# The first chunk's head inside the last projections, and state-only turns without end-of-turn waits and dummies

### What does this kernel compute?

```python
xn = _rmsnorm(x, g_mix_pre)
proj = jnp.einsum('btd,de->bte', xn, w_in)
mixed = (ps + (ps_prev - ps) * mu_shift).astype(f32)
...
log_w = -jax.nn.softplus(-(decay_bias + jnp.tanh(xw) @ w_decay_up)) - 0.5
decay = jnp.exp(-jnp.exp(log_w))
a = jax.nn.sigmoid(iclr_bias + xa @ w_iclr_up)
kk = heads(k * k_k)
kk = kk / jnp.maximum(jnp.sqrt(jnp.sum(kk * kk, axis=-1, keepdims=True)), 1e-12)
k = k * (1.0 + (a - 1.0) * k_a)
...
def step(s, inp):
    r_t, w_t, k_t, v_t, kk_t, a_t = inp
    sa = jnp.einsum('bhvk,bhk->bhv', s, -kk_t)
    s = (s * w_t[:, :, None, :] + sa[..., None] * (kk_t * a_t)[:, :, None, :]
         + v_t[..., None] * k_t[:, :, None, :])
    return s, jnp.einsum('bhvk,bhk->bhv', s, r_t)
```

### What does the change do?

The head of chunk 0 moves from the start of phase B into the last ten jobs of phase A's last group; its constants are loaded behind the first ten weight slabs at the start of phase A, its tiles share one region with the raw input and with later phases, and it takes the two PSUM banks that the row sums had. At the start of phase B stay the cumulative decays, the exponentials and the scaled keys of chunk 0. In turns 2 to 13 GpSimd and the DMA queue's engine no longer wait for all engines' end of the turn before, the three dummy matmuls in front of those turns are left out, and the correction of the third group writes to a bank of its own, so that it doesn't wait for the sum of the first group to be taken. The diff, cut:

```diff
+XPART = KB * WIDTH
+NEARLY_IN = 10
...
+        self.space = self.sb("space", [P, 3 * XPART + 2900])
+        self.pD = self.ps("pD", [P, 2, 512])
+        self.used = 4 * RB * P + H * P
...
+        self.S = {x: self.sem(x) for x in "hbs mhs tws kq sq tw ss z tz ld ssc rn rb rt kn a tha f ic km".split()}
+    def take(self, n):
+        self.used += n
+        return self.space[:, self.used - n:self.used]
+    def work(self, i):
+        return self.space[:, i * RB * P:(i + 1) * RB * P].rearrange("p (b t) -> p b t", b=RB)
...
+            for dst, name in ((first.kk, "kk"), (first.ka, "ka"), (first.bicl, "bicl"), (first.hsel, "hsel"), (first.wdec, "wdec"),
+                              (first.trip, "trip"), (first.mask, "mask"), (first.lvl, "lvl"), (first.w1, "w1")):
+                sp.dma_start(dst, io[name]).then_inc(first.first_in, 16)
+            sp.dma_start(first.wiclr[64:P], io["wiclr"]).then_inc(first.first_in, 16)
...
+                if j == job0(NG - 1) + 4:
+                    sp.wait_ge(ss_done, done(NG - 1))
+                    for b in range(2):
+                        sp.wait_ge(stored[b], landed(n_stored(NST - 2 + (NST - 2 + b) % 2) - 1))
+                    sp.dma_start(fm[:, STATE[0]:19], dr["fm"][:, STATE[0]:19, 0:P]).then_inc(first.f_in, 16)
...
+            pool.memset(first.mhalf, -0.5).then_inc(S["mhs"], 1)
+            pool.wait_ge(first.first_in, landed(NEARLY_IN - 1))
+            pool.wait_ge(first.f_in, landed(0))
+            pool.wait_ge(proj_done, done(used(0) - 1))
+            pool.tensor_tensor(kn, fm[:, RB:2 * RB], first.kk[:, :, None].broadcast_to([P, RB, P]), ALU.mult).then_inc(S["kq"], 1)
+            pool.wait_ge(S["kq"], done(0))
+            pool.tensor_tensor(sq, kn, kn, ALU.mult).then_inc(S["sq"], 1)
+            pool.wait_ge(S["ssc"], done(0))
+            pool.wait_ge(S["mhs"], done(0))
+            pool.tensor_tensor(rn[:, 1], rn[:, 0], first.mhalf, ALU.pow).then_inc(S["rn"], 1)
+            pool.wait_ge(S["f"], done(0))
+            pool.tensor_tensor(km, km, fm[:, RB:2 * RB], ALU.mult).then_inc(S["km"], 1)
...
+            def head_in():
+                act.wait_ge(first.first_in, landed(NEARLY_IN - 1))
+                act.activation(first.hbicl, first.bicl, ACT.Copy, scale=0.5).then_inc(S["hbs"], 1)
+                act.activation(first.hka, first.ka, ACT.Copy, scale=0.5).then_inc(S["hbs"], 1)
+                act.activation(first.cka, first.ka, ACT.Copy, scale=-0.5, bias=1.0).then_inc(S["hbs"], 1)
+                act.wait_ge(first.f_in, landed(0))
+                act.activation(tw[0:64], fm[0:64, 18], ACT.Tanh).then_inc(S["tw"], 1)
+            def head_decay():
+                act.wait_ge(proj_done, done(used(0) - 1))
+                act.wait_ge(S["z"], done(0))
+                act.activation(ld.rearrange("p (c k) -> p c k", c=2), pD[:, :, 0:384], ACT.Tanh, scale=0.5).then_inc(S["tz"], 1)
+            def head_rates():
+                act.wait_ge(S["a"], done(0))
+                act.wait_ge(S["hbs"], done(2))
+                for b in range(RB):
+                    ins = act.activation(ic[:, b], pD[:, b // 3, b % 3 * P:b % 3 * P + P], ACT.Tanh, scale=0.5, bias=first.hbicl[:, b:b + 1])
+                ins.then_inc(S["tha"], 1)
+                act.wait_ge(S["tha"], done(0))
+                for b in range(RB):
+                    ins = act.activation(km[:, b], ic[:, b], ACT.Identity, scale=first.hka[:, b:b + 1], bias=first.cka[:, b:b + 1])
+                ins.then_inc(S["f"], 1)
+                act.wait_ge(S["f"], done(0))
+                act.activation(ic, ic, ACT.Copy, scale=0.5, bias=0.5).then_inc(S["ic"], 1)
             for j in range(used(0), len(JOBS)):
                 s, i = JOBS[j][0], j - used(0)
+                if j == last_job - 9:
+                    head_in()
+                if j == last_job - 6:
+                    head_decay()
+                if j == last_job - 3:
+                    head_rates()
...
+            def decays():
+                dve.wait_ge(S["tz"], done(0))
+                dve.tensor_scalar(ld, ld, LOGW / 2, LOGW / 2, ALU.mult, ALU.add).then_inc(S["ld"], 1)
+                dve.tensor_scalar(rn[:, 0], pD[:, 0, 384:384 + H], 1e-24, None, ALU.max).then_inc(S["ssc"], 1)
+            def inverse_norms():
+                dve.wait_ge(S["rn"], done(0))
+                dve.tensor_copy(be.rearrange("p b t -> p (b t)").rearrange("p (h d) -> p h d", h=H),
+                                rn[:, 1, :, None].broadcast_to([P, H, HD])).then_inc(S["rb"], 1)
+            def unit_keys():
+                dve.wait_ge(S["rt"], done(0))
+                for c in range(2):
+                    pv = pD[:, c, 0:384].rearrange("p (b t) -> p b t", b=3)
+                    kv = kn[:, 3 * c:3 * c + 3]
+                    ins = dve.scalar_tensor_tensor(kv, kv, -1.0, pv, ALU.mult, ALU.mult)
+                ins.then_inc(S["kn"], 1)
...
+                if j == last_job - 6:
+                    decays()
+                if j == last_job - 4:
+                    inverse_norms()
+                if j == last_job - 1:
+                    unit_keys()
...
+            def head_sums():
+                pe.wait_ge(first.first_in, landed(NEARLY_IN - 1))
+                pe.wait_ge(row_kept, done(NG - 1))
+                pe.wait_ge(ms_done, done(NG - 1))
+                pe.wait_ge(S["sq"], done(0))
+                for b in range(RB):
+                    mm = pe.matmul(pD[:, 0, 384 + 2 * b:386 + 2 * b], sq[:, b], first.hsel, start=True, stop=True)
+                mm.then_inc(S["ss"], 1)
+                pe.wait_ge(S["tws"], done(1))
+                pe.wait_ge(S["tw"], done(0))
+                for c in range(2):
+                    mm = pe.matmul(pD[:, c, 0:384], tw, first.wdec[:, 384 * c:384 * c + 384], start=True, stop=True)
+                mm.then_inc(S["z"], 1)
+            def head_rates():
+                pe.wait_ge(first.f_in, landed(0))
+                pe.wait_ge(S["ssc"], done(0))
+                for b in range(RB):
+                    mm = pe.matmul(pD[:, b // 3, b % 3 * P:b % 3 * P + P], first.wiclr[64:P, b * P:b * P + P], fm[64:P, 18], start=True, stop=True)
+                mm.then_inc(S["a"], 1)
+            def spread_norms():
+                pe.wait_ge(cons, landed(2))
+                pe.wait_ge(S["rb"], done(0))
+                pe.wait_ge(S["tha"], done(0))
+                for b in range(RB):
+                    mm = pe.transpose(pD[:, b // 3, b % 3 * P:b % 3 * P + P], be[:, b], ident)
+                mm.then_inc(S["rt"], 1)
...
+                if j == last_job - 7:
+                    head_sums()
+                if j == last_job - 4:
+                    head_rates()
+                if j == last_job - 1:
+                    spread_norms()
...
+        correction = lambda g, n: bank(pC, g, n) if g < 2 else bank(pB, 1, n)
...
+        linked = lambda t: 1 < t < NPRE
+        LINKED = ("pe", "act", "dve", "pool", "sp",)
...
         def begin(eng, me, t):
             for e, s in turn.items():
-                if e != me and t:
+                if e != me and t and not (linked(t) and me in LINKED):
                     eng.wait_ge(s, done(t - 1))
...
-        FIRST = (("kk", kk), ("ka", ka), ("bicl", bicl), ("hsel", hsel), ("ident", ident), ("wdec", wdec), ("trip", trip))
-        CONSTS = (("w1", w1), ("mask", mask), ("lvl", lvl), ("tris", tris), ("wgate", wgate), ("lnw", lnw), ("lnb", lnb), ("rk", rk),
+        CONSTS = (("tris", tris), ("wgate", wgate), ("lnw", lnw), ("lnb", lnb), ("rk", rk),
                   ("pmap", pmap), ("pscale", pscale), ("cnt0", cnt0), ("cnt1", cnt1))
-        NFIRST, NCONST = len(FIRST) + 1, len(CONSTS)
+        NCONST = len(CONSTS)
...
-                    key_squares(0)
-                    key_norms(0)
-                    keys(0)
+                    scaled_keys(0)
...
+                scaled_keys(t)
+            def scaled_keys(t):
+                n = size(t)
...
-                    head_in(0)
-                    head_decay(0)
-                    head(0)
+                    exponentials(0)
...
+            def exponentials(t):
+                n, u = size(t), t % 2
+                wd = n + 1
+                act.wait_ge(S["sn"], done(t - 2))
+                act.wait_ge(S["c"], done(t))
+                for decays, sign, sem in ((ep, 1.0, "ep"), (em, -1.0, "em")):
+                    for c in range(2):
+                        sums = pA[:, c, 0:3 * (P + 1)].rearrange("p (b w) -> p b w", b=3)[:, :, 0:wd]
+                        ins = act.activation(decays[:, u, 3 * c:3 * c + 3, 0:wd], sums, ACT.Exp, scale=sign)
+                    ins.then_inc(S[sem], 1)
...
-                    head(0)
-                    inverse_norms(0)
-                    unit_keys(0)
...
-                        dve.tensor_tensor(tt[0:n, u, hs, 0:n], tt16[0:n, hs, 0:n], bank(pC, g % 2, n), ALU.add).then_inc(S["ttf"], 1)
```

(94 more changed lines are left out.)

85 lines of the change are left out of this document (34 added, 51 removed).

### What did one profiled run look like?

How to read it: one execution, slowest core, us unless ns; L and a number is a source line. 1 busy time by engine, 2 the same in 40 slices (tenths; PEclk the granted TensorE clock), 3 DMA queues, 4 the chain that set the end, 5 groups by cost and what they waited for, 6 DMA issues and landing times. The chain is left out here.

```text
span 1565.9 us, 34157 instructions; the slowest of 8 cores (1544.3 to 1565.9 us)
## 1 busy us (share of the span) xinstructions
PE 1360.1 (87%) x14185; PEld 1226.3 (78%) x14185; DVE 1011.9 (65%) x1986; ACT 671.4 (43%) x1268; POOL 407.1 (26%) x313
## 2 busy tenths in 40 slices
PE   5989999999947888888888888888887879899996
PEld 5979999999936776777667777777675659799996
DVE  4655555689237877777777787777656337577742
ACT  4210110132235656556665565566435214454531
POOL 1100000066213334333433344333243420200001
PEclk8979999999968999999999999999988759899998
DMA  5621221245330000000000000010000037265650
GB/s 165 189 79 51 84 69 48 74 129 177 104 107 19 23 24 23 24 23 20 6 24 23 24 24 24 24 35 11 30 8 1 8 118 231 84 203 182 211 167 28
DMA packets 81591, 113.40 MB, mean 72 GB/s; under 512 B 13536, under 2 KB 65120, under 8 KB 81440
## 3 DMA queue, kind: packets, MB, share of 16 engines
q1 hardware_dynamic: 81440, 111.23, 22.9%
HBM read 92.60 MB, written 18.61 MB: 71 GB/s over the span
## 5 line engine op out<-in xcount | busy, mean ns | idle before, releaser
L63 PE MATMUL a_pp<-a_xh,a_wh 128*128 128x384 f32 (+2 forms) x824 | 267.1, 324 | 15.2 <-DVE a_wl L182 10.6
L64 PE MATMUL a_pp<-a_xl,a_wh 128*128 128x384 f32 (+2 forms) x824 | 265.1, 322 | 0.0
L65 PE MATMUL a_pp<-a_xh,a_wl 128*128 128x384 f32 (+2 forms) x824 | 265.0, 322 | 0.0
L992 DVE TENSOR_TENSOR b_x<-b_pB,b_lvl 128x512 f16<-128x512 f32 (+1 forms) x246 | 157.8, 673 | 59.1 <-PE b_pB L1358 58.4
L63 PEld LDWEIGHTS a_pp<-a_xh,a_wh 128*128 128x128 f32 x824 | 161.6, 196 | 17.2 <-issue 11.6
L64 PEld LDWEIGHTS a_pp<-a_xl,a_wh 128*128 128x128 f32 x824 | 161.4, 196 | 0.0
L65 PEld LDWEIGHTS a_pp<-a_xh,a_wl 128*128 128x128 f32 x824 | 161.3, 196 | 0.0
L1616 DVE TENSOR_TENSOR c_wl<-k_masked,c_wh 128x1024 fp32r<-128x1024 f32 (+1 forms) x76 | 99.3, 1308 | 42.4 <-ACT c_wh L1573 40.5
L1358 PE MATMUL b_pB<-b_t,b_ph 128*128 128x128 f16 (+1 forms) x984 | 95.3, 220 | 34.8 <-DVE b_x L992 11.5
L1573 ACT ACTIVATE c_wh<-k_masked 128x1024 fp32r<-128x1024 f32 (+1 forms) x76 | 85.5, 1128 | 82.1 <-PE c_pb L65 33.2
L1358 PEld LDWEIGHTS b_pB<-b_t,b_ph 128*128 128x128 f16 (+1 forms) x984 | 59.6, 97 | 65.9 <-ACT b_t L823 28.3
(11 more groups left out here) (293 smaller groups left out, 3712.5 us busy)
## 6 DMA issues: line engine op xcount, KB each, us to landing
k_masked<-in_w_ffn_in SPq DMA_DIRECT2D x44, 512.0 KB, 4.6
a_wraw<-in_w_in SPq DMA_DIRECT2D x38, 512.0 KB, 4.7
b_fm<-s_fm SPq DMA_DIRECT2D x14, 832.0 KB, 5.0
k_masked<-in_w_ffn_out SPq DMA_DIRECT2D x16, 704.0 KB, 4.2
s_fm<-a_out SPq DMA_DIRECT2D x52, 192.0 KB, 1.9
a_xraw<-in_xT SPq DMA_DIRECT2D x16, 384.0 KB, 5.9
s_fm<-a_out SPq DMA_DIRECT2D x33, 128.0 KB, 1.7
k_masked<-in_w_branch SPq DMA_DIRECT2D x8, 512.0 KB, 6.2
```

Source lines behind the costliest of these rows:

```text
L63: pe.matmul(out, lhs[0], rhs[0], start=first, stop=False)
L64: pe.matmul(out, lhs[0], rhs[1], start=False, stop=False)
L65: return pe.matmul(out, lhs[1], rhs[0], start=False, stop=last)
L992: dve.tensor_tensor(x16[0:n, hs, 0:n], bank(pB, g % 2, n), lb, ALU.mult).then_inc(S["xm"], 1)
```

### How long did it take before?

| | before |
|---|---|
| time, median of 3 (lowest, highest) | 1567.55 us (1564.34, 1631.92) |
| profiled execution, its own time | 1567.81 us |
| span of its slowest core (core 6) | 1565.9 us |
| spans of the 8 cores | 1544.3 to 1565.9 us |
| granted TensorE clock, mean of core 6 | 0.931 of full speed |
| TensorE busy (matmul) | 1360.1 us, 87% |
| VectorE / ScalarE / GpSimd busy | 1011.9 / 671.4 / 407.1 us |
| 0 to 434 us (phase A): TensorE busy, granted clock | 407.22 us, 0.95 |
| 434 to 461 us: TensorE busy, granted clock | 7.81 us, 0.57 |
| 461 to 482 us: TensorE busy, granted clock | 12.82 us, 0.66 |
| 840 to 960 us (turns): TensorE busy, VectorE busy, clock | 103.94 us, 90.13 us, 0.97 |
| moved by DMA in the second fortieth of the span | 189 GB/s |

### Faster or slower?

Run time stayed within half a per cent, down by 0.44%.

| | before | after |
|---|---|---|
| time, median of 20 (lowest, highest) | 1566.78 us (1560.59, 1641.31) | 1558.29 us (1553.25, 1622.81) |
| ratio after / before, 95% interval | | 0.9956 (0.9943 to 0.9969) |
| spans of the 8 cores | 1544.3 to 1565.9 us | 1537.6 to 1555.4 us |
| granted clock of the slowest core | 0.931 (core 6) | 0.939 (core 0) |

The kernel became faster by 0.44%, about 7 us, where 15 were forecast. (The highest times of both belong to disturbed executions, which the ratio leaves out.)

What follows compares the result with a forecast made beforehand. TensorE was taken to bound phase A and most of every turn, except the start of phase B, where it is nearly idle. The terms 20 - 5.4 - 2 + 2 gave about 15 us gained, or 1553 us, range 1543 to 1563.

Steps and rivals of the forecast that it cites:

- the products themselves: Phase A's last group: the head's products in TensorE's queue between projections, at full clock, cost 5.4 us in all.
- The start of phase B: Only the masked tile's clearing and 4.45 us from VectorE's to TensorE's first product remain; masked products start near 453, gaining 20 us.
- Their inputs are ready several jobs ahead, so I expect no stalls: Phase A: TensorE would not wait for inputs of the moved head's products, so no waiting time was counted.
- The loads: Early phase A: constants, about 1.1 MB, add some 6 us of queue near 41 us; 2 us allowed for TensorE.
- The turns: 1.35 us wait and 0.81 us dummies leave TensorE's queue, waits grow; 0.2 us gained in each of 12 turns, 2 us.
- The rival that the prediction named (idle time lowers the clock): Turns: without dummies TensorE idles nearly 3 us; 3 us lost in each of 12, near 1589 us; no separate chance.

### Why was the prediction right in direction and too high in size?

**Main cause.** The change takes 18.7 us out of the start of phase B and gives 12.4 us back in phase A, where 7.4 were forecast; the turn part, counted as a gain of 2 us, loses 1 to 2 in the state-only turns. The largest piece that the forecast lacked is 4.7 us of waits, and of the lower clock that comes with them, around the first products that moved into phase A; the next is 3.5 us by a load amid the last weight slabs. That leaves a ratio of 0.9956 (0.9943 to 0.9969), about 7 us, where the sum said 15, and this only with 4.4 us in later turns for which the forecast had no term. The measured 1558.3 us lie inside the range of 1543 to 1563, but by a sum in which several errors partly cancel.

The 12.4 us of phase A are 3.9 us for the products themselves (5.4 forecast), 4.7 for waits and clock (nothing forecast), 3.5 for the features' load (nothing forecast), and 0.3 left over from its start (2 forecast).

**The start of phase B: right.** The forecast was that only the clearing of the masked tile (7.74 us) and the three VectorE products behind it remain, and that 20 us are gained. The stretch from the last projection to the first masked product went from 39.1 to 20.4 us. (In the kernel before, the clearing ends at 440.97 + 7.74 = 448.7 us and not at 448.5, which shifts the forecast start by 0.2 us.)

**"Their inputs are ready several jobs ahead, so I expect no stalls": wrong.** This is the step that failed most. The products' own time was even less than forecast (2.4 us for the sums of the squares and the decays, 1.5 for rates and transposes), but the two projection jobs with the sums and decays between them (6.4 us before) grew by 7.1 us. GpSimd makes the key squares only after its last weight part, and that ends about when TensorE arrives; ScalarE's tanh sits behind sigmoids that wait for VectorE. TensorE waited 1.3 to 2.9 us, 2.25 in the mean of the eight cores, and on seven of them the granted clock fell to its lower level, of 1.2 GHz instead of 2.4 (0.72 of full speed in the mean over the 12 us from 400 us on core 6), so that sums of 1.47 us took up to 2.39 and decays of 1.54 up to 2.91, and the job behind them was slow as well. With the squares alone moved earlier, TensorE waited for the tanh instead, in seven cores, 1.1 to 2.9 us, and in six of them the clock still fell. With squares and tanh both moved earlier, the two jobs took 8.8 to 8.9 us in all eight cores instead of 13.5 in the mean, at full clock throughout. So 4.7 us of the lost gain are waits (2.25 us) and the lower clock that comes with them (the rest). The Trainium skill, "TensorE: Matmul & The Clock Gate", section "HAM oscillation — how this bites in real kernels", describes the same pattern, waits between bursts of matmuls after which the next burst runs at the lower clock; the rows here agree (a granted clock of 1.00 in the 4 us up to 400 us on core 6, 0.72 in the 12 us that hold the wait and the products behind it).

**The loads: one right, one left out.** 2 us were allowed for the constants ahead of the first stores, and none for chunk 0's features, which are now read back from memory amid the last group's weight slabs and stores. With the constants loaded at group 3 the second group's first job ended at 91.9 us instead of 94.8; over all runs the constants cost about 2.6 us there, of which 1.7 are left some 250 us later, so the 2 us were about right. The features cost 3.5 us: on core 0 VectorE waited up to 6.6 us for a store to land before it could reuse its buffer, and TensorE then up to 1.8 us for a bank. With that load issued behind the last weight slab, the sixteen jobs in question (13 to 28 of the last group, counted from 0) went from 54.7 back to 50.9 us (51.2 before), and the kernel took 1550.9 us, ratio to before 0.9912 (0.9884 to 0.9941).

**The turns: right that the turn keeps its length, wrong in the 2 us of gain.** The forecast said that a 1.35 us wait and 0.81 us of dummies leave TensorE's queue, that the wait for VectorE before the masked products grows by as much, and that 2 us are left over in all. The wait did grow (from 0.58 to 2.36 us), and a turn at full clock is 0.11 us shorter (43.84 to 43.73 us). But almost every turn now has a stretch of low clock behind that wait (92 of 96 turns, 42 before): from masked products to transposes a turn takes 8.00 us instead of 7.27, and the mean turn is 44.46 us instead of 44.33. The turn part alone on the kernel before gave a ratio of 0.9998 (0.9984 to 1.0012), with 1.8 us more between the starts of turns 0 and 13 (1.2 in the changed kernel; single cores of one execution differ by some 4). The rival that the prediction named (idle time lowers the clock) is thus what happened, but at far less than the 3 us per turn that it was given. Putting the dummies back recovered about half of the loss (40 turns without low clock again) and did not change the kernel's time measurably; what the rest is due to, most likely that two separate waits with work between them became one, is argued and was not tried by itself.

VectorE is what TensorE waits for before the masked products, and the second of its three products there takes 2.28 us where its neighbours of the same size take 0.96 and 0.94, while GpSimd works on the scaled keys. The Trainium skill, "SBUF — State Buffer", section "Who interferes with whom", says that a VectorE instruction with two inputs in SBUF and a GpSimd instruction that reads SBUF exclude each other. The trace agrees: GpSimd's product (2.29 us) begins 0.16 us after VectorE's first one, which keeps its 0.96 us, and lies over the second for 1.46 us. In one later turn GpSimd begins first and lies over VectorE's first product instead, on core 0 of the changed kernel:

```profile
1139.54 2.42 POOL L894 TENSOR_TENSOR b_ke<-f_space,b_em 128x768 f32<-128x768 f32 x1 [0.64 <-ACT b_em L998]
...
1140.30 2.48 DVE L1082 SCALAR_TENSOR_TENSOR f_space<-f_space 128x768 f32<-128x768 f32 x1
...
1142.81 1.06 DVE L1085 TENSOR_TENSOR f_space<-f_space,b_em 128x768 f32<-128x768 f32 x1
```

There the first takes 2.48 us and the second 1.06, in all eight cores. What the turns would gain without that overlap was not tried.

**Not forecast at all:** the turns that make outputs, behind turn 13, took 229.0 us instead of 233.4. Counted from the start of turn 13 it is 233.5 instead of 237.1, with 74.9 us of low clock instead of 83.3; at half speed the 8.4 us less are worth up to 4.2. With the turn part alone the 229.0 were 231.7 us, with the dummies put back 232.4, and 228.3 to 229.6 in the four other runs that have both parts. Why the clock is low for less time there stays open.

The features' load, the waits and the constants were mended one at a time (1550.9, 1553.3 and 1554.1 us, where the changed kernel has 1558.3); a kernel with all of it was not run.

### What carries over to other kernels?

Work that moves out of an idle stretch into a full one is priced by more than its own duration: ask for each of its inputs which engine makes it, what stands ahead of that in the engine's queue, and when that is done, since in-order queues on GpSimd and ScalarE decide it and not the program's distance in jobs. A wait of 2 us ahead of such products cost itself and, in the mean, again as much in lower clock (4.7 us in all). And count what the moved work reads: a load of 832 KB amid a stream of weights and stores cost 3.5 us where the same load behind the stream cost nothing. Removing a wait on an engine that waits for another a few microseconds later gained nothing here (0.9998), and more turns then saw a low clock.

### What did the runs show of the hardware?

The granted clock fell around single waits of 0.8 to 2.9 us ahead of the sums or the decays. Over the six kernels that have the new head (eight cores each), 38 passages had such a wait: in 33 the clock fell, in five (waits of 0.84, 1.03, 1.52, 1.59 and 2.48 us) it did not, so the length of the wait alone does not settle it. In the ten passages without a wait it never fell, and the products took 1.40 us for the twelve sums and 1.54 for the four decay products. In the turns, a wait of 2.4 us once in 44 us went with a low stretch in 92 of 96 turns, where waits of 1.35 and 0.6 us with 0.8 us of dummies between them went with one in 42.
